# Another order of the query groups, and bisections whose midpoints GpSimd moves, in a streaming encoder step

## The edit

The groups of query rows run with tiles 4 to 7 first and 0 to 3 last. Tiles 5 to 7 are bisected in project_queries, 1 to 4 in attend_sample, all on ScalarE, which now only counts; GpSimd moves the midpoint. In attend_sample two tiles are bisected in turns, with a row buffer for each tile, and VectorE only closes. The index scores of the samples are computed for two streams at once: two 64-wide matmuls write the two halves of the partitions, and one head-sum matmul takes both. The inverse-norm row is loaded for a group at a time, and the index queries have two buffers instead of three.

```diff
-    GROUPS = [(0, TG), (3 * TG, TG), (2 * TG, TG), (TG, TG), (SEQ, P)]
+    GROUPS = [(TG, TG), (3 * TG, TG), (2 * TG, TG), (0, TG), (SEQ, P)]
-    XR, RAW, WR, OUTS, QIS, ACCS = 10, 6, 4, 3, 3, 4
+    XR, RAW, WR, OUTS, QIS, ACCS = 10, 6, 4, 3, 2, 4
-        RB = sb("RB", [P, NT * P])
+        RB = [sb(f"RB{i}", [P, TG]) for i in range(2)]
...
-        FIRST_TURN = QBLK + QBLK // 2
+        FIRST_TURN = QBLK + 6
+        TURNS = (1, 4, 7)
...
# project_queries, GpSimd
-            for j, t in enumerate(tiles):
+            def scored(j):
+                t = tiles[j]
                 pool.wait_ge(s_bd, BD * j + 2)
...
+            for s in range(STEPS):
+                for c in TURNS:
+                    if turn(s, c) is not None:
+                        i, h = turn(s, c)
+                        if h == 0:
+                            pool.wait_ge(s_bd, BD * (tiles.index(early.tiles[i]) + 1))
+                        relay_move(pool, early, i, h, powers, bd)
+                for j in range(len(tiles)):
+                    if last_unit[j] in units_of(s):
+                        scored(j)
# project_queries, ScalarE
-                    if c % 4 == 2:
-                        turn(2 * (s - FIRST_TURN) + c // 4)
+                    if c in TURNS and turn(s, c) is not None:
+                        i, h = turn(s, c)
+                        relay_count(act, early, i, h, (i - 1, HALVINGS - 1) if i > 0 and h == 0 else None)
...
+def relay_count(act, relay, i, h, last):
+    if last is not None:
+        act.wait_ge(relay.s_count[last[0]], last[1] + 1)
+    mid, cnt = relay.v[i][:, 2:3], relay.v[i][:, 3:4]
+    if h == 0:
+        act.wait_ge(relay.s_load[i], 16)
+    else:
+        act.wait_ge(relay.s_mid[i], h)
+    act.activation(relay.junk[:, 0:relay.keys(i)], relay.row(i), ACT.Sign, bias=mid if h else 0.0, scale=-1.0,
+                   accum_out=cnt).then_inc(relay.s_count[i], 1)
+
+def relay_move(pool, relay, i, h, powers, bounds):
...
+    if h == HALVINGS - 1:
+        return
+    pool.wait_ge(relay.s_count[i], h + 1)
+    pool.tensor_scalar(step, cnt, n - 2 * TOPK + 0.5, 0.5, ALU.is_le, ALU.subtract).then_inc(relay.s_step[i], 1)
+    pool.wait_ge(relay.s_step[i], h + 1)
...
+        pool.tensor_scalar(mid, step, widths[:, h:h + 1], mid, ALU.mult, ALU.add).then_inc(relay.s_mid[i], 1)
...
# attend_sample
-    PLAN = [(0, 0)] * 2 + [(2, 4)] * (B - 2) + [(1, 1), (4, 1)] * (B - 2) + [(1, 3), (4, 5)] * 2 + [(4, 5)] * B
+    PLAN = [(0, 2)] * 2 + [(2, 2)] * (B - 2) + [(5, 1)] * (2 * B) + [(4, 1)] * 2 + [(0, 2)] * (B - 2)
+    TURNS = [(i, h) for a in range(0, len(hosted), 2) for h in range(HALVINGS) for i in (a, a + 1)]
...
+        def pool_section(pool, section):
+            for i, h in act_plan[section]:
+                relay_move(pool, on["act"], i, h, powers, bd)
             for j, (kind, i) in enumerate(closing):
-                if closed_in[j] in sections:
+                if closed_in[j] == section:
                     hand_over(pool, on[kind], i, HD, s_close, s_store, j, scores, masks)
...
# TensorE, index part
+            def scores(c):
+                pe.wait_ge(s_kt2, 2 * c + 2)
+                pe.wait_ge(s_ka[2 * c], 16)
+                pe.wait_ge(s_ka[2 * c + 1], 16)
...
-                    mm = pe.matmul(LG[:, a:a + size], QI[:, b, :, :].rearrange("p h i -> p (h i)"),
-                                   KA[:, b, a:a + size], start=True, stop=True)
+                    for r in range(2):
+                        mm = pe.matmul(LG[r * DH:(r + 1) * DH, a:a + size],
+                                       QI[DH:P, 2 * c + r, 0:H_I, :].rearrange("p h i -> p (h i)"),
+                                       KA[DH:P, 2 * c + r, a:a + size], start=True, stop=True,
+                                       tile_position=(DH, r * DH))
...
-                    mm = pe.matmul(SC[:, k, 0:size], WS[:, b, :], R[b % 2][:, a:a + size],
-                                   start=(b == 0), stop=(b == B - 1))
+                    mm = pe.matmul(SC[:, k, 0:size], WS[:, c, :], R[c % 2][:, a:a + size],
+                                   start=(c == 0), stop=(c == B // 2 - 1))
...
-FIRST = [1, 2]
-EARLY = [7, 6, 5], [4, 3]
+FIRST = [5, 6, 7]
+EARLY = [1, 2, 3, 4]
```

More of the change, by code:

```diff
@@ L505, in project_queries @@
         s_c = sem("s_c")
+        s_rb = [sem(f"s_rb{i}") for i in range(2)]
         s_wr = [sem(f"s_wr{i}") for i in range(WR)]
@@ L526, in project_queries, with turn @@
         BD = 4
-        FIRST_TURN = QBLK + QBLK // 2
+        FIRST_TURN = QBLK + 6
+        TURNS = (1, 4, 7)
         s_pow = sem("s_pow")
-        early = Chain(rows.tiles, rows.S, rows.v, rows.widths,
-                      sb("junk", [P, max(n_of[t] for t in rows.tiles)], mybir.dt.int8), limits, sem("s_pick"),
-                      [sem(f"s_row{i}") for i in range(len(rows.tiles))])
+        early = Relay(rows.tiles, rows.S, rows.v, rows.widths,
+                      sb("junk", [P, max(n_of[t] for t in rows.tiles)], mybir.dt.int8),
+                      *([sem(f"s_{name}{i}") for i in range(len(rows.tiles))]
+                        for name in ("row", "width", "count", "step", "mid")))
+        def turn(s, c):
+            k = len(TURNS) * (s - FIRST_TURN) + TURNS.index(c)
+            return divmod(k, HALVINGS) if 0 <= k < len(early.tiles) * HALVINGS else None
         def stored(engine, s):
@@ L561, in load_w, with load_rb @@
                 sp.dma_start(w_raw[k % WR], w[:, BLOCKS[k], :, :]).then_inc(s_wr[k % WR], 16)
+            def load_rb(gi):
+                a, size = GROUPS[gi]
+                if gi >= 2:
+                    sp.wait_ge(s_q, (gi - 1) * QBLK)
+                sp.dma_start(RB[gi % 2][:, 0:size], rinv[N_META + a:N_META + a + size, 0].partition_broadcast(P))\
+                    .then_inc(s_rb[gi % 2], 16)
             sp.dma_start(gain_sb[:, :], gain).then_inc(s_gain, 16)
@@ L571, in _ @@
                 load_w(k)
-            sp.dma_start(RB[:, :], rinv[N_META:ROWS, 0].partition_broadcast(P)).then_inc(s_c, 16)
+            load_rb(0)
+            load_rb(1)
             sp.dma_start(W[:, :, :], kv[N_META:N_META + SEQ, KV:KVW].rearrange("(t p) h -> p t h", p=P))\
@@ L601, in _ @@
                     store(s - 1)
+                if 0 < gi < NGR - 1 and bi == 1:
+                    load_rb(gi + 1)
             store(STEPS - 1)
@@ L622, in _ @@
             halving_widths(pool, powers, s_pow)
-            most_below(pool, limits, early.tiles, s_pow)
             for j in range(QIS):
                 index_queries(j)
-            for j, t in enumerate(tiles):
+            def scored(j):
+                t = tiles[j]
                 pool.wait_ge(s_bd, BD * j + 2)
@@ L633, in _ @@
                     index_queries(j + QIS)
+            pool.wait_ge(s_pow, HALVINGS)
+            for s in range(STEPS):
[8 more added lines that the diff above has]
+                        scored(j)
         @block.tensor
@@ L702, in high_part @@
                                QF[s % 2][:, :].rearrange("p (t q) -> p t q", q=P), ACT.Copy).then_inc(s_qhi, 1)
[L704 to L711, removed]
             act.wait_ge(s_gain, 16)
@@ L790, in evict @@
                 if s == 0:
-                    dve.wait_ge(s_c, 48)
+                    dve.wait_ge(s_c, 32)
+                if bi == 0:
+                    dve.wait_ge(s_rb[gi % 2], 16 * (gi // 2 + 1))
                 if gi == NGR - 1:
@@ L992, in picking_plan, with keys, row @@
     assert len(closed) == act_tiles + dve_tiles + early, (len(sections), bisected, closed)
+    return act_plan, dve_plan, order, [closed[key] for key in order]
+@dataclass
+class Relay:
+    tiles: list
+    S: list
+    v: list
+    widths: list
+    junk: object
+    s_load: list
+    s_width: list
+    s_count: list
+    s_step: list
+    s_mid: list
+    s_pick: object = None
+    def keys(self, i):
+        return N_META + P * (self.tiles[i] + 1)
+    def row(self, i):
+        return self.S[i][:, 0:self.keys(i)]
@@ new lines, in relay_count @@
+def relay_count(act, relay, i, h, last):
[9 more added lines that the diff above has]
+def relay_move(pool, relay, i, h, powers, bounds):
+    n, t = relay.keys(i), relay.tiles[i]
+    mid, cnt, step = (relay.v[i][:, k:k + 1] for k in (2, 3, 4))
+    widths = relay.widths[i]
+    if h == 0:
+        pool.tensor_scalar(widths[:, :], powers[:, :], bounds[:, t:t + 1], None, ALU.mult)\
+            .then_inc(relay.s_width[i], 1)
+    if h == HALVINGS - 1:
[3 more added lines that the diff above has]
+    pool.wait_ge(relay.s_step[i], h + 1)
+    if h == 0:
+        pool.wait_ge(relay.s_width[i], 1)
+        pool.tensor_scalar(mid, step, widths[:, 0:1], None, ALU.mult).then_inc(relay.s_mid[i], 1)
+    else:
+        pool.tensor_scalar(mid, step, widths[:, h:h + 1], mid, ALU.mult, ALU.add).then_inc(relay.s_mid[i], 1)
@@ new lines, in closing_plan @@
+def closing_plan(sections, turns, early, lag):
+    act_plan, dve_plan, order = [], [], []
+    turns = list(turns)
```

(125 more changed lines are left out.)

3 lines of the change are left out of this document (1 added, 2 removed).

## The computation

```python
z = rmsnorm(h) @ w_in                      # queries, keys, values of groups A and B, and of the index
# group A: 8 heads x 64, each query attends to its top 256 keys by the index score
rel = relu(einsum('bqhd,bld->bqhl', qi, ki) * D_IDX ** -0.5)      # 4 index heads
score = einsum('bqhl,bqh->bql', rel, wi * H_I ** -0.5)            # -inf where not admissible
sel = top_k(score, 256); o_a = softmax(qa . ka[sel] - slope * dist) @ va[sel]
# group B: 4 heads, two maps each, 128-wide values, all admissible keys
o_b = (softmax(map 0) - lam * softmax(map 1)) @ vb
h = h + concat(o_a, rmsnorm(o_b) * (1 - lam_init)) @ w_o
h = h + relu(rmsnorm(h) @ w_up) ** 2 @ w_down;   y = rmsnorm(h)
```

## The kernel as it stood

| | |
|---|---|
| time, median of 3 runs | 3733.44 us (3726.95 to 3735.19) |
| the profiled execution: its own time, its span | 3736.99 us, 3735.2 us |
| busy: PE, PEld, DVE, ACT, POOL | 3428.3 (92%), 2927.8 (78%), 2078.3 (56%), 1911.4 (51%), 254.8 (7%) us |
| last matmul of project_queries, first of attend_sample | 634.81 us, 645.85 us |
| first matmul of a job of group B, of group A, first matmul of the prompt's attention | 691.80, 791.44, 904.74 us |
| granted TensorE clock, 560 to 620, 740 to 800, 860 to 920 us | 1.00, 0.75, 0.64 |
| busy in 740 to 800 us: PE, DVE, ACT; DMA share and rate | 29.55, 57.20, 46.18 us; 0.90, 280 GB/s |

### Profiler output for the unedited kernel

How to read it: one execution, slowest core, us unless ns; L and a number is a source line. 1 busy time by engine, 2 the same in 40 slices (tenths; PEclk the granted TensorE clock), 3 DMA queues, 4 the chain that set the end, 5 groups by cost and what they waited for, 6 DMA issues and landing times. The chain is left out here.

```text
span 3735.2 us, 50774 instructions
## 1 busy us (share of the span) xinstructions
PE 3428.3 (92%) x19481; PEld 2927.8 (78%) x19481; DVE 2078.3 (56%) x3631; ACT 1911.4 (51%) x3105; POOL 254.8 (7%) x450
## 2 busy tenths in 40 slices
PE   8997998656899799999999789999998999999998
PEld 6886877335788688877888688888887888799997
DVE  4334566795565677677666555555554433543334
ACT  2223574774565587776775355565553333332232
POOL 0000001000011100011000100110001000100000
PEclk9998999876999999999999899999999999999999
DMA  5557444853631323343332721111113322421211
GB/s 164 155 143 236 144 134 134 295 183 98 162 78 52 141 91 118 123 147 117 106 110 85 237 54 45 48 46 41 24 63 129 108 91 90 135 91 68 91 68 51
DMA packets 236323, 419.52 MB, mean 112 GB/s; under 512 B 33120, under 2 KB 134112, under 8 KB 227136
## 3 DMA queue, kind: packets, MB, share of 16 engines
q1 hardware_dynamic: 196192, 338.38, 28.4%
q0 software_dynamic: 15712, 66.83, 5.4%
q10 hardware_dynamic: 24192, 11.24, 1.4%
HBM read 335.69 MB, written 80.12 MB: 111 GB/s over the span
## 5 line engine op out<-in xcount | busy, mean ns | idle before, releaser
L1413 PE MATMUL rPV<-rV,rPTr 128*128 128x64 f32 (+1 forms) x2592 | 337.6, 272 | 1.9 <-ACT rPTr L1481 1.9
L1413 PEld LDWEIGHTS rPV<-rV,rPTr 128*128 128x128 f32 x2592 | 327.4, 192 | 11.0 <-DVE rO L1570 1.8
L1481 ACT ACTIVATE rPTr<-rTP 128x512 f32<-128x512 f32 (+1 forms) x360 | 189.5, 553 | 269.9 <-PE rTP L1402 267.5
L2672 ACT ACTIVATE gRU<-rLG 128x512 f32<-128x512 f32 (+1 forms) x64 | 41.7, 652 | 498.0 <-PE rLG L2489 498.0
L2489 PE MATMUL rLG<-gA_hi,gW_hi 128*128 128x320 f32 (+2 forms) x784 | 223.0, 334 | 7.9 <-DVE gW_lo L2711 6.1
L2489 PE MATMUL rLG<-gA_hi,gW_lo 128*128 128x320 f32 (+2 forms) x784 | 222.5, 334 | 0.0
L1465 ACT ACTIVATE rX<-rX,rmx 128x1168 f32<-128x1168 f32 (+7 forms) x128 | 210.1, 1642 | 24.2 <-DVE rmx L1533 24.2
L2489 PE MATMUL rLG<-gA_lo,gW_hi 128*128 128x320 f32 (+2 forms) x784 | 222.5, 333 | 0.0
L2489 PE MATMUL pLG<-fA_hi,fW_hi 128*128 128x512 f32 (+1 forms) x544 | 208.3, 383 | 14.7 <-DVE fW_lo L2711 11.0
L1007 ACT ACTIVATE fajunk<-faS,fav 128x2064 int8<-128x2064 f32 (+4 forms) x120 | 205.4, 1712 | 11.7 <-DMA y<-fY 9.4
L2489 PE MATMUL pLG<-fA_hi,fW_lo 128*128 128x512 f32 (+1 forms) x544 | 207.6, 382 | 0.0
(11 more groups left out here) (474 smaller groups left out, 8814.8 us busy)
## 6 DMA issues: line engine op xcount, KB each, us to landing
fW_raw<-w_up SPq DMA_DIRECT2D x32, 1024.0 KB, 5.1
fW_raw<-w_down SPq DMA_DIRECT2D x32, 1024.0 KB, 5.0
gW_raw<-w_up SPq DMA_DIRECT2D x32, 1024.0 KB, 5.1
gW_raw<-w_down SPq DMA_DIRECT2D x32, 1024.0 KB, 4.9
qT<-qOUT SPq DMA_DIRECT2D x40, 512.0 KB, 3.3
sKB<-cache_kb SPq DMA_DIRECT2D x8, 2048.0 KB, 11.1
sVB<-cache_vb SPq DMA_DIRECT2D x8, 2048.0 KB, 11.4
kT<-ktz ACTq DMA_DIRECT2D x17, 640.0 KB, 4.8
```

Of the source, the lines that this page charges most:

```text
L1413: mm = pe.matmul(pv[:, 0:size], PTr[n % 3][:, j - 4 * k, :], V[:, j, a:a + size], start=(j == 0), stop=(j == blk[t] - 1))
L1481: act.activation(PTr[n % 3][:, 0:size, :], TP[bank_use[("p", n)] % 2][:, 0:size, :], ACT.Copy).then_inc(s_pt, 1)
L2672: act.activation(RU[:, 0:nt * P].rearrange("p (n w) -> p n w", n=n), UP[f % 2][:, 0:n, 0:width], ACT.Relu).then_inc(s_ru, 1)
```

## A guess before measuring

The prediction took TensorE to bound the query projection and streaming to limit group B in the sample stage. Gains of 1 + 4 + 16 = 21 us gave 3712 us, range 3693 to 3729.

## On the chip

The kernel needs nearly the same time, 0.28% more.

The changed kernel takes 3742.66 us (median of 20 executions, 3734.26 to 3747.66), the kernel before 3731.97 us (20 executions, 3726.23 to 3735.19). The ratio is 1.0028, with a 95% interval of 1.0021 to 1.0034: about 10 us slower.

What follows compares the result with a forecast made beforehand.

Steps and rivals of the forecast that it cites:

- the first paragraph: Query projection: TensorE-bound, matmul work unchanged, only reordered; early counts keep ScalarE far from full; shorter tail gains 1 us.
- The rival that was named: Sample stage: GpSimd stuck behind VectorE's closing or mask store, ScalarE awaiting midpoints, 100 turns; about 3755 us; slower 0.08.
- index part: Sample stage, index scores: passes worth 16.7 us go, but VectorE's first softmax step was already late; counted as nothing.
- group A: Sample stage, eight jobs: 14 us from fewer, shorter bisection turns, some 2 us from TensorE idling less; 16 us gain.
- group B: Sample stage, jobs waiting for key loads: streaming stays the limit; half of 2 MB score rows not read back, 4 us gain.
- the end of the projection: Query projection's tail: last tile 528 keys wide instead of 1040, so the tail shrinks; 1 us gain.

## Review

### Why the prediction was wrong

The forecast was 3712 us, 21 us less than before; the changed kernel took 3742.66 us against 3731.97 us. The direction was wrong, although the sample stage, on which the forecast rested, gained more than foretold.

**The main cause.** The change lets three bisection turns (a count by ScalarE, then a new midpoint from GpSimd) run on ScalarE in the first step of the last group of the query projection, the rows of the samples. They took 5.2 us, from 619.1 to 624.3 us, and TensorE stood for 4.2 us because the scores ahead of it were not taken out of PSUM. Its clock fell from 1.00 to 0.50 and stayed there to the end of the group, 669 us. Three runs test this, beside a kernel before of 3735.8 us (3735.11 us for the first):

- With the turns moved out of the first steps of the groups the kernel took 3730.18 us, and its executions fell in two sets, 3717 to 3719 and 3727 to 3738 us. In the traced one, 3727 us, TensorE waited 2.2 us for the queries of a tile and the clock fell all the same.
- With the queries loaded earlier, before instead of after the store of the scores, and the turns left in place, it took 3743.16 us: no gain.
- With both it took 3720.46 us, 15.3 us under the kernel before, and in its trace the clock was 1.00 to the end of the group.

In the other direction, 4.5 us of work that nothing reads, put on ScalarE at the same place in the kernel before, with nothing else changed, cost 17.6 us.

The cost of it in the traces: from its first matmul to the stage's last, the sample group took 57.3 us in the changed kernel and 32 us with both waits gone (40.3 us before, with more index work in it). Of these 25 us, 4 are the wait; the other 21 are put down to the clock.

**The step that failed** is the first paragraph. It says that the projection is bound by TensorE, that its matmul work does not change and that "the early counts keep ScalarE far from full", and so counts a gain of 1 us. The projection took 36 us more, 366.4 instead of 330.4 us. The argument goes by busy shares: ScalarE was busy for 13.6 to 16.1 of every 20 us from 452 to 612 us, against 12.9 to 15.6 us before. They do not say where in ScalarE's program the turns stand. In the trace the eviction that TensorE waited for came only after the three turns that stand ahead of it in that program. A turn there is 1.35 us of counting, and the next must wait 0.8 us for its midpoint. Between evictions that wait can pass under other work; with three turns in a row it could not.

The same happened at the start of the third and fourth groups, 2.6 and 3.9 us of wait with the clock at 0.91 and 0.83 in the 20 us around it. Ahead of the last group the projection took 309.1 instead of 290.2 us. About 8 of these 19 us are index work that the new order brought forward, an estimate from the last group at full clock, 32 instead of 40 us. For the rest the waits for score evictions account in the main, 12.4 instead of 5.5 us, with the two dips of the clock. This part is not cured by moving the turns out of the first steps: with that done, and the queries loaded early, it still took 307.4 us, with 12.9 us of waits, the longest in steps that now had four turns. So the turns cost something in other steps as well. How few to a step would cost nothing was not tested.

**The rival that was named** had GpSimd, held up by VectorE's closing of a tile (the operations that make its mask) or a mask store, keep ScalarE waiting for midpoints. That happened: GpSimd stood 7.0 and 9.8 us for VectorE's closings, and ScalarE waited 5.3 and 9.8 us behind it, 15 of the 24.7 us that it waited for midpoints in the sample stage. But these two waits fell in its index part, ahead of the attention jobs, and the first job's softmax had to wait for VectorE's closings anyway. What slowed the kernel was another thing, the chain of counts and midpoints in the projection; the rival counted the 100 turns of the sample stage alone. Its price was also mis-added: half a microsecond on 100 turns, less 16 us in group A, gives about 3767 us and not 3755.

**The terms of the sum**, for the three parts of the sample stage (index scores, jobs of group B, jobs of group A) and the end of the projection:
- The index part: 0 us foretold, 4.5 us lost. Halving its score passes gained nothing, as foretold, because VectorE first had to close tiles of 784, 912 and 1040 keys. The mask stores between these closings kept it idle for 6.6 and 3.6 us, and TensorE's wait for its first softmax step grew from 6.2 to 9.9 us.
- Group B: 4 us gain foretold for fewer bytes, 4.5 us lost. From its second job on the wait for key loads hardly changed, 23.8 instead of 24.4 us; the wait for ScalarE's copies grew from 14.6 to 18.6 us, where ScalarE now has five turns to each half of a job. That the turns are the reason was not tested by a run.
- Group A: 16 us foretold, 33.8 us gained (97.1 us to 63.3 us). TensorE's idle time fell by 17.5 us, with the wait for ScalarE's copies down from 15.5 to 5.2 us, as foretold. Its busy time for the same matmuls fell by 16.3 us, from 70.1 to 53.8 us, at a granted clock of 0.92 instead of 0.74; this was counted with 2 us.
- The end of the projection: 1 us foretold. From its last matmul to the sample stage's first it is 8.1 instead of 11.0 us, and 10.1 us where the clock held.

So the forecast missed the clock twice, with opposite signs: 21 us lost in the last group of the projection, 16 gained in group A. That the kernel without the two waits comes near the forecast, 15.3 us gained against 21, is in part luck: in its trace group A gains 35.6 us, and the projection, the index part and group B lose 8.9, 4.8 and 5.5 us.

### What to carry to other kernels

Before side work is moved onto an engine that feeds a bound engine, look at the program order at the seams, the steps that have none of the regular work between the pieces, and not at the engine's busy share: three pieces that cost little between evictions cost much in a row. Where a wait of a few microseconds may fall on TensorE, price it at its length plus half of the time that TensorE then spends at half clock. Against the last group without waits, a wait of 1.8 us cost 2.3 us in one trace, where the clock held; one of 2.2 us cost 17.6 us and one of 4.2 us 25 us, where it fell and stayed down. In the kernel before, one of 3.1 us cost 6.5 us in a trace where the clock came back within the group. And when one wait is taken away, look for the next one in the same place, here a load that had one buffer less, before the result is judged.

### What the runs showed of the hardware

The clock of TensorE fell to 1.2 GHz behind a single wait of 2.2 us (for late queries, with the turns moved), 3.1 us (with ScalarE made late in the kernel before) and 4.2 us (in the changed kernel), each in an otherwise unbroken row of matmuls. The Trainium skill, "TensorE: Matmul & The Clock Gate", section "HAM oscillation — how this bites in real kernels", says that waits between bursts of matmuls send the engine back to half clock; the traces agree (0.50 from 625 us on in the changed kernel, 1.00 throughout its last group in the kernel with the turns moved and the queries loaded early).

What was not expected is how long it lasts. In the changed kernel the clock stayed at 0.50 for 44 us, although matmuls followed each other without a gap, those of 128 columns 0.21 us apart instead of 0.11. In other places it was back after a few microseconds: at 446 us of the same trace after about 3 us, and in the traced execution of the kernel before with ScalarE made late, after some 7 us, in a row of 128-column matmuls too. The same page, section "What's actually happening", has activity of the engine release the throttle; the traces agree in these two places, and the 44 us of the changed kernel do not bear it out. The other three executions with ScalarE made late lost 17 to 23 us; that their clock stayed down is concluded from the clock over their span, 0.956 to 0.957 against 0.959. And a wait of 1.8 us left the clock at 1.00 in one trace, while one of 2.2 us brought it to 0.50 in another. What decides between these is left open. Executions of one kernel lay apart with the clock over their span: with the turns moved, four took 3717 to 3719 us at 0.962 to 0.964 and six 3727 to 3738 us at 0.956 to 0.959.
